# Two routers that transpose X itself, with the norm's weight and root moved behind the products

## The chip, the cores and the metric

The kernel runs on one core of one Trainium2 chip. The metric is the device time of one execution in microseconds. A profiled execution gives the trace from which the rows below are read.

## The reference

Two blocks follow each other on x, 256 tokens of 1024 features, all in fp32.

```python
# first block
mixed = gate_nsa * (o_nsa @ w_br_nsa) + gate_hg * (o_hg @ w_br_hg)
x = x + mixed @ w_out
h = rmsnorm(x, ffn_norm)                      # x / sqrt(mean(x^2) + eps) * ffn_norm
grp_logits = h @ w_grp + b_grp                # 4 groups
exp_logits = h @ w_rtr + b_rtr                # 32 experts, 8 in each group
# best group, its 2 best experts, weight softmax(top 2) * softmax(groups)[best]
x = x + sum_e combine[:, e] * ((silu(h @ w_gate[e]) * (h @ w_up[e])) @ w_down[e])   # d_ff 512
x = rmsnorm(x, final_norm)
# second block: mod = silu(c) @ w_ada + b_ada = sh1, sc1, g1, sh2, sc2, g2
x = x + g1 * (concat(attn_out, ssm_out) @ w_out_2)
h = rmsnorm(x, norm2_g) * (1 + sc2) + sh2
logits = h @ w_router_2 + b_router_2          # 32 experts, the 4 best, softmax over them
x = x + g2 * moe(h, w1_2, b1_2, w2_2, b2_2)   # d_ff 1024, clipped SwiGLU
return rmsnorm(x, final_g_2)
```

The expert weights are nearly all of the bytes: 32 experts of three 1024 x 512 matrices in the first mixture, 32 of 1024 x 2048 and 1024 x 1024 in the second.

## The kernel before, in words

The five engines run programs of their own that meet at semaphores. The program is cut into parts (`with nc.Block()`, line 557 for the first): at the end of a part every engine waits until all have reached it. One part holds the first block's token mixing and its router; the next is the first mixture; then come the second token mixing with its router, the second mixture, and the last norm.

All large weights go through one stream. SP issues them in 2 MB units (`load_unit`, line 248 in the first parts, line 1631 in the mixtures) into a ring of six slots, `ring`; two more units of each mixture go into tiles beside it (`aside`). The semaphore `units_used` counts the units that are done with, in their order, and SP waits for it before each load into a slot. TensorE raises it after the last product with a unit, or ScalarE does, after it has copied the result of an ada unit (words A0 to A11, slices of w_ada_2). What comes behind a waiting load in SP's queue waits too: `z_loads` (from line 1750), 22 small loads of SSM parameters, bias and norm rows for the second block, issued at the start of the first mixture's part and ahead of the first unit that this part loads.

`ORDER` is a hand-written list of words that every engine follows (`follow`), each doing its own share of a word; it ends in "Bh1 Bn L0 A11 T1 L1". In `Bn` TensorE multiplies with w_out, units K_OUT and K_OUT + 1 (line 1188), for two token tiles of 128 and two halves of 512 columns; VectorE adds each result to `X` (line 789). Then comes the router, with the class `Norm`: ScalarE squares X with a running sum (`act_squares`, line 365) and takes the root (line 370), VectorE forms root and weighted row (`dve_half`, line 348: X times root times norm weight, written transposed-ready into `hn`), TensorE transposes `hn` in eight pieces (`pe_tile`, line 391), ScalarE copies these to `hT` (line 379), TensorE multiplies with the router's weights (`pe_logits`, line 401) and adds the bias as a matmul with one row (line 402). VectorE's `choose` (lines 422 to 445) finds the experts. Tile 0's transposes stand between the products of tile 1; its logits (L0) come after the two slots of w_out have been given back (`pe.sem_inc(units_used, 2)`); then A11, and tile 1's transposes and logits.

The second router (`Out`, steps of `ORDER2`) does the same with `n3`: TensorE spreads scale and shift rows over the partitions (line 1885), then makes the products with the second unit of w_out_2 (`mix`, line 2149), tile by tile; VectorE multiplies each by the gate row g1 and adds it to X (`add_mixed`, line 2431); after all of them three slots are given back, and transposes and logits of both tiles follow. Just ahead of it stands the GLU step with its sigmoid on ScalarE (line 2274). ScalarE loads the router's weights and bias in `Bn` and in `Rows`.

`mixture` works on groups of four experts (first) or two (second), over capacity slots of 128 token columns. In each group TensorE gathers the tokens with a one-hot matrix: `gather`, line 1361, makes xg, transposed, in two PSUM banks, and ScalarE copies them in two instructions to `xgT` (`gather_kept`, line 1367). Then follow the up products (line 1425 in the first, line 1430 in the second mixture), the activation, transposes of hidden values, whose copies ScalarE makes (line 1514), and the down products (lines 1469 and 1473). ScalarE's program runs the next group's gather copies just ahead of the copies of hidden values. In the last group of the first mixture `prepare_pe` and `prepare_act` (lines 1912 to 1943) use TensorE and ScalarE between the products for the second block's parameters.

Of the kernel before, what the change touches and what calls it, by code (L numbers as in the profile page):

```python
# [7 lines left out]
ALU = mybir.AluOpType  # L8
# [6 lines left out]
EPS = 1e-6  # L15
# [65 lines left out]
def bass_block_pair(nc, A, out):  # L81

    top = ExitStack()
    with top:
# [40 lines left out]
        tied = sbuf(top, "tied", [128, NT, 72])  # L125
        ps = top.enter_context(nc.psum_tensor("ps", [128, 8, 512], F32))
# [16 lines left out]
        def rows(w, t0, t1, nt):  # L143
# [9 lines left out]
                "Bh0 Qt3 A10 SigN Qv3 Bh1 Bn L0 A11 T1 L1"  # L153
# [131 lines left out]
        class Norm:  # L285


            def __init__(self, tag, shift=None, gain=None):
                self.tag, self.shift, self.gain = tag, shift, grow[:] if gain is None else gain
                self.sum, self.squares = S(tag + "_added"), 0  # L290
                self.sq, self.sd, self.rt = S(tag + "_squares"), S(tag + "_variance"), S(tag + "_root")
                self.hn, self.tr, self.ev = S(tag + "_normed"), S(tag + "_transposed"), S(tag + "_hT")
# [16 lines left out]
            def dve_stats(self, v, link):  # L309
                for i in range(NT):  # L310
                    link(nc.vector.tensor_tensor_reduce(out=junk[:], in0=X[:, i, :], in1=X[:, i, :], scale=1.0,
                                                        scalar=0.0, op0=ALU.mult, op1=ALU.add,
                                                        accum_out=st[:, i:i + 1]))
                nc.vector.tensor_scalar(st[:, 2:4], st[:, 0:2], 1.0 / D, EPS, ALU.mult, ALU.add).then_inc(self.sd, 1)
                v.wait_ge(self.rt, 1)
                link(nc.vector.reciprocal(st[:, 4:6], st[:, 2:4]))

            def dve(self, v, link):
                self.dve_stats(v, link)
                for i in range(NT):  # L320
                    o = hn[:, i].rearrange("q t p -> q p t")
                    x = X[:, i, :].rearrange("q (p t) -> q p t", t=KC)
                    g = grow[:].rearrange("q (p t) -> q p t", t=KC)
                    ins = nc.vector.scalar_tensor_tensor(out=o, in0=x, scalar=st[:, 4 + i:5 + i], in1=g,
                                                         op0=ALU.mult, op1=ALU.mult)
                    if self.shift is not None:
                        link(ins)
                        b = self.shift.rearrange("q (p t) -> q p t", t=KC)
                        ins = nc.vector.tensor_tensor(o, o, b, ALU.add)
                    ins.then_inc(self.hn, 1)  # L330

            def dve_tile(self, v, link, i):

                self.dve_root(v, link, i)
                for b in range(2):
                    self.dve_half(v, link, i, b)

            def dve_root(self, v, link, i):
                v.wait_ge(self.rt, i + 1)
                link(nc.vector.reciprocal(st[:, 4 + i:5 + i], st[:, 2 + i:3 + i]))  # L340

            def dve_half(self, v, link, i, b):
                o = hn[:, i].rearrange("q t p -> q p t")
                x = X[:, i, :].rearrange("q (p t) -> q p t", t=KC)
# [14 lines left out]
            def act_squares(self, a, i, n, added, scratch):  # L359

                a.wait_ge(self.sum, added)
                w = D // n[1]
                c = slice(n[0] * w, n[0] * w + w)
                last = n[0] == n[1] - 1
                nc.scalar.activation(scratch[:, 0:w], X[:, i, c], ACT.Square, accum_out=st[:, i:i + 1]).then_inc(self.sd, 1)
                self.squares += 1
                a.wait_ge(self.sd, self.squares)
                if last:
                    first = K("eps") if n[1] == 1 else st[:, 7:8]
                    nc.scalar.activation(st[:, 2 + i:3 + i], st[:, i:i + 1], ACT.Sqrt, scale=1.0 / D, bias=first).then_inc(self.rt, 1)  # L370
                else:
                    nc.scalar.activation(st[:, 7:8], st[:, i:i + 1], ACT.Identity, scale=1.0 / D, bias=K("eps")).then_inc(self.sd, 1)
                    self.squares += 1
                    a.wait_ge(self.sd, self.squares)

            def act_hT_half(self, a, i, b, banks):

                a.wait_ge(self.tr, 2 * i + b + 1)
                nc.scalar.activation(hT[:, 4 * b:4 * b + 4, i * 128:i * 128 + 128],
                                     ps[:, banks[i][b], :].rearrange("p (t q) -> p t q", t=4), ACT.Copy).then_inc(self.ev, 1)  # L380

            def act_hT(self, a, i, banks):
                for b in range(2):
                    self.act_hT_half(a, i, b, banks)

            def pe_tile(self, pe, i, banks):

                for t in range(KC):
                    if t % 4 == 0:
                        pe.wait_ge(self.hn, 2 * i + t // 4 + 1)  # L390
                    ins = nc.tensor.transpose(ps[:, banks[i][t // 4], (t % 4) * 128:(t % 4) * 128 + 128], hn[:, i, t, :], ident)
                    if t % 4 == 3:
                        ins.then_inc(self.tr, 1)

            def pe_logits(self, pe, i, q_in, q_n, q_lg, wr, brow, nr, logits):

                pe.wait_ge(q_in, q_n)
                for t in range(KC):
                    if t % 4 == 0:
                        pe.wait_ge(self.ev, 2 * i + t // 4 + 1)  # L400
                    nc.tensor.matmul(ps[:, logits[i], 0:nr], hT[:, t, i * 128:i * 128 + 128], wr[:, t, :], start=t == 0, stop=False)
                nc.tensor.matmul(ps[:, logits[i], 0:nr], K("ones", 1), brow, start=False, stop=True).then_inc(q_lg, 1)

            def pe(self, pe):
                for t in range(KC):
                    for i in range(NT):
# [2105 lines left out]
```

## Time and profile before

| | |
|---|---|
| median of 3 runs | 1891.49 us (1890.41 to 1892.83) |
| span of the profiled execution | 1888.2 us |
| busy share of the span | PE 85%, PE weight load 41%, DVE 24%, ACT 13%, POOL 6% |
| DMA | 683.76 MB, mean 362 GB/s; SP's queue 87.3% of 16 engines' span |

The span is that of one profiled execution; it lies 3.3 us below the median of the runs. The busy share of PE counts pipelined matmuls and doesn't say that PE is at its peak. PEclk is the granted TensorE clock as a share of full speed.

### The profile page before, as it was taken

How to read it: one execution, taken by the hardware profiler on the slowest of the kernel's cores; microseconds unless marked ns; L12 is line 12 of the kernel's file. 1: busy time of each engine (PE TensorE's matmuls, PEld its weight loads, DVE VectorE, ACT ScalarE, POOL GpSimd, SP SyncE). 2: the span in 40 equal slices, each digit the busy share in tenths (PEclk: the TensorE clock that was granted, in tenths of full speed). 3: DMA queues.
4: the chain of work that ended last, by engine and by line, in shares of the span. 5: the costliest groups of instructions: out<-in, count | busy, mean ns of one | idle time of the engine just before them, and what ended most of it. 6: DMA issues, size and time to landing. Idle time of an engine off the chain costs nothing. (4 is left out here: it accounts for less than half of the span.)

```text
span 1888.2 us, 23754 instructions
## 1 busy us (share of the span) xinstructions
PE 1603.2 (85%) x9872; PEld 778.1 (41%) x9872; DVE 451.1 (24%) x751; ACT 254.9 (13%) x466; POOL 115.8 (6%) x267
## 2 busy tenths in 40 slices
PE   7999998676656768698899999889998899988897
PEld 6665545333323334474533333333333333333333
DVE  2632313110101101596422122121221212211122
ACT  3224222000000001214310000000000000000001
POOL 0030000793000000000000000000000000000000
PEclk9999998887788888898799999999999999999999
DMA  9656866999999999723588999999999999999995
GB/s 328 220 197 253 271 248 206 426 427 428 428 428 428 428 428 426 247 89 146 235 345 365 428 428 428 428 428 428 428 428 428 427 428 428 428 428 428 428 428 219
DMA packets 90559, 683.76 MB, mean 362 GB/s; under 512 B 18135, under 2 KB 21384, under 8 KB 53640
## 3 DMA queue, kind: packets, MB, share of 16 engines
q1 hardware_dynamic: 86466, 678.20, 87.3%
q10 hardware_dynamic: 4038, 4.79, 0.8%
q8 instruction: 40, 0.66, 0.1%
q14 instruction: 15, 0.12, 0.0%
HBM read 681.91 MB, written 1.05 MB: 362 GB/s over the span
## 5 line engine op out<-in xcount | busy, mean ns | idle before, releaser
L1430 PE MATMUL ps<-ring,hT 128*64 128x512 f32 x2048 | 466.3, 612 | 57.7 <-DMA ring<-in_w_dram 57.6
L1430 PEld LDWEIGHTS ps<-ring,hT 128*64 128x64 f32 x2048 | 159.4, 140 | 361.8 <-issue 360.1
L1425 PE MATMUL ps<-ring,hT 128*32 128x256 f32 x2048 | 161.6, 481 | 96.1 <-DMA ring<-in_w_up_dram 61.9
L1473 PE MATMUL ps<-ring,Wp 128*64 128x512 f32 x992 | 216.3, 594 | 14.3 <-ACT Wp L1514 14.3
L1425 PEld LDWEIGHTS ps<-ring,hT 128*32 128x32 f32 x2048 | 81.5, 133 | 177.1 <-issue 123.5
L1473 PEld LDWEIGHTS ps<-ring,Wp 128*64 128x64 f32 x992 | 69.9, 137 | 150.9 <-issue 133.0
L1564 DVE TENSOR_SCALAR Wp<-ps 128x1024 f32<-128x1024 f32 x16 | 19.6, 1225 | 462.9 <-PE ps L1430 462.9
L1507 ACT ACTIVATE mod<-Wp 128x1024 f32<-128x1024 f32 x16 | 17.0, 1061 | 794.9 <-DVE Wp L1564 794.9
L1002 PE MATMUL ps<-ring,hT 128*128 128x512 f32 (+1 forms) x288 | 120.8, 573 | 0.0
L1469 PE MATMUL ps<-ring,m_hidT 128*32 128x512 f32 x480 | 68.3, 720 | 31.0 <-DMA ring<-in_w_down_dram 31.0
L1002 PEld LDWEIGHTS ps<-ring,hT 128*128 128x128 f32 x288 | 53.4, 190 | 57.4 <-issue 55.8
L1578 DVE TENSOR_TENSOR hT<-ps,Wp 128x512 f32<-128x512 f32 x32 | 20.6, 686 | 231.9 <-PE ps L1473 231.9
L1491 PE MATMUL ps<-hT,mod 128*128 128x512 f32 x128 | 59.2, 605 | 12.8 <-DVE hT L1578 12.8
L1361 PEld LDWEIGHTS ps<-mod,hn 128*128 128x128 f32 x544 | 63.7, 196 | 13.4 <-issue 13.0
L1361 PE MATMUL ps<-mod,hn 128*128 128x128 f32 x544 | 66.9, 282 | 0.3 <-DVE mod L1353 0.3
L1560 DVE TENSOR_TENSOR m_hid<-m_sg,ps 128x512 f32<-128x512 f32 x8 | 8.5, 1067 | 234.8 <-PE ps L1425 234.8
L1367 ACT ACTIVATE hT<-ps 128x512 f32<-128x512 f32 x52 | 28.2, 595 | 204.8 <-PE ps L1361 204.8
L1584 DVE TENSOR_TENSOR X<-X,ps 128x512 f32<-128x512 f32 x64 | 43.9, 687 | 18.2 <-PE ps L1491 18.2
L1469 PEld LDWEIGHTS ps<-ring,m_hidT 128*32 128x32 f32 x480 | 16.8, 129 | 76.3 <-issue 45.1
L2065 PE MATMUL ps<-hT,ring 128*128 128x256 f32 x192 | 43.6, 386 | 0.0
L1491 PEld LDWEIGHTS ps<-hT,mod 128*128 128x128 f32 x128 | 23.0, 189 | 49.8 <-DVE hT L1578 25.1
L2065 PEld LDWEIGHTS ps<-hT,ring 128*128 128x128 f32 x192 | 36.6, 193 | 6.7 <-issue 1.8
(459 smaller groups left out, 1427.7 us busy)
## 6 DMA issues: line engine op xcount, KB each, us to landing
ring<-in_w_dram SPq DMA_DIRECT2D x190, 2048.0 KB, 17.1
ring<-in_w_gate_dram SPq DMA_DIRECT2D x32, 2048.0 KB, 19.2
ring<-in_w_up_dram SPq DMA_DIRECT2D x32, 2048.0 KB, 19.9
ring<-in_w_down_dram SPq DMA_DIRECT2D x30, 2048.0 KB, 21.2
ring<-in_w_in_dram SPq DMA_DIRECT2D x14, 2048.0 KB, 16.4
ring<-in_w_ada_dram SPq DMA_DIRECT2D x12, 2048.0 KB, 11.1
ring<-in_w_out_dram SPq DMA_DIRECT2D x4, 2048.0 KB, 16.6
Wp<-in_w_down_dram SPq DMA_DIRECT2D x2, 2048.0 KB, 11.0
```

The source lines that it names most:

```text
L1002: ins = nt.matmul(ps[:, 6 + m % 2, 0:width], hT[:, t, h * 128:h * 128 + 128], w[:, t, :], start=t == 0, stop=t == KC - 1)
L1361: ins = nc.tensor.matmul(ps[:, A0 + t // 4, (t % 4) * 128:(t % 4) * 128 + 128], hn[:, i, t, :], Pm[:, i, :], start=i == 0, stop=i == NT - 1)
L1367: ins = nc.scalar.activation(xgT[:, 4 * b:4 * b + 4, :].rearrange("p t c -> p (t c)"), ps[:, A0 + b, :], ACT.Copy)
L1425: ins = nt.matmul(ps[r:r + 32, u // 2, c:c + 256], xgT[:, t, x:x + 32], w[:, 512 * t:512 * t + 512].rearrange("q (p b s) -> q b p s", b=2, ...
L1430: ins = nt.matmul(ps[64 * e:64 * e + 64, b, :], xgT[:, 2 * u + t, 64 * e:64 * e + 64], w[:, c:c + 512], start=False, stop=u == 3 and t == ...
L1469: ins = nt.matmul(ps[r:r + 32, C0 + u, :], hidT[:, 2 * u + t % 2, x:x + 32], w[:, c:c + 512], start=t == 0, stop=t == 3, tile_position=(0, ...
L1473: ins = nt.matmul(ps[r, C0 + h, :], hidT[:, 4 * u + t, r], w[:, c:c + 512], start=u == 0 and t == 0, stop=4 * u + t == FT - 1, tile_positi ...
L1491: ins = nt.matmul(ps[:, (A0, C0)[i] + h, :], GT[:, i, :], y[:, 512 * h:512 * h + 512], start=True, stop=True)
L1564: nv.tensor_scalar(gm, ps[:, 0:2, :].rearrange("p b c -> p (b c)"), 7.0, None, ALU.min).then_inc(clip, 1)
L1578: nv.tensor_tensor(y[:, 512 * h:512 * h + 512], ps[:, C0 + h, :], gain[:, 512 * h:512 * h + 512], ALU.mult).then_inc(y_dve, 1)
L1584: ins = nv.tensor_tensor(X[:, i, c], X[:, i, c], ps[:, b + h, :], ALU.add)
L2065: ins = nt.matmul(ps[:, 5, 0:256] if n == 0 and cb else ps[:, 6 + n % 2, cb * 256:cb * 256 + 256], w[:, t, c:c + 128], hT[:, t, :], start= ...
```

## The change

Both routers no longer transpose a normed row, but X itself: `pe_turn` reads X with a step of eight elements, in groups of four transposes, as soon as the half of X that it needs has been added. To make this possible the products with w_out take the columns of every eight that belong to t = 0 to 3 or t = 4 to 7 (`part`), not the first or second 512. The router's weights are multiplied by the norm's weight once, on POOL (`weigh`); in the second block also by 1 + scale, and the shift's share of the logits is put into the bias by nine matmuls (18 instructions) in the first mixture's last group (`prepare_pe`, u == 4). The root, 1 / sqrt, and the bias enter in `choose`'s first step, one scalar_tensor_tensor in place of a copy. ScalarE writes the normed X without weight to `hn` (`act_normed`) for the gather. The norm's weight, and in the second mixture the shift, are put on the gathered columns, where they are per-partition operands: `gather_kept` becomes eight copies of 128 columns each; at the start of a mixture VectorE does four of the eight (`xg_dve`).

TensorE's order in `Bn` and `Out`: the transposes and logits of tile 0 and half of tile 1's transposes stand among the products of tile 1, ahead of the release of slots; A11 moves behind all logits. ScalarE's loads of the first router's weights move from `Bn` to `Gate`, and are of the norm's column in place of the row; those of the second router move to the head of `z_loads`. Four small DMAs of ScalarE (`prepare_act`) put the second norm's weight and shift into columns. In the second block the GLU step gives back three slots and `Out` one, in place of one and three; the spread of scale and shift rows goes away, that of g2 (mixture's gain) stays, behind the logits.

```diff
+    "Bh0 Qt3 A10 SigN Qv3 Bh1 Bn A11"
 FILL = [w for w in ORDER.split() if w[0] in "FA" and w[1].isdigit()]
...
+def part(self, ap, h):
+    return ap.rearrange("q (p t) -> q p t", t=KC)[:, :, 4 * h:4 * h + 4]
+
+def act_square(self, a, i, h, scratch):
+    a.wait_ge(self.sum, 2 * i + h + 1)
...
+def act_sqrt(self, a, i):
+    a.wait_ge(self.sd, self.squares)
+    nc.scalar.activation(st[:, 2 + i:3 + i], st[:, i:i + 1], ACT.Sqrt, scale=1.0 / D, bias=st[:, 7:8]).then_inc(self.rt, 1)
...
+def act_normed(self, a, i):
+    a.wait_ge(self.iv, i + 1)
+    nc.scalar.activation(hn[:, i].rearrange("q t p -> q p t"), X[:, i, :].rearrange("q (p t) -> q p t", t=KC), ACT.Copy,
+                         scale=st[:, 4 + i:5 + i])
+
+def act_turned(self, a, i, h, banks, xT):
+    a.wait_ge(self.tr, 2 * i + h + 1)
+    nc.scalar.activation(xT[:, 4 * h:4 * h + 4, i * 128:i * 128 + 128],
+                         ps[:, banks[i][h], :].rearrange("p (t q) -> p t q", t=4), ACT.Copy).then_inc(self.ev, 1)
+
+def pe_turn(self, pe, i, h, banks):
+    pe.wait_ge(self.sum, 2 * i + h + 1)
+    for t in range(4 * h, 4 * h + 4):
+        ins = nc.tensor.transpose(ps[:, banks[i][h], (t % 4) * 128:(t % 4) * 128 + 128],
+                                  X[:, i, :].rearrange("q (p t) -> q t p", t=KC)[:, t, :], ident)
+    ins.then_inc(self.tr, 1)
+
+def pe_logits(self, pe, i, h, q_lg, xT, wr, nr, logits):
+    pe.wait_ge(self.ev, 2 * i + h + 1)
+    for t in range(4 * h, 4 * h + 4):
+        ins = nc.tensor.matmul(ps[:, logits[i], 0:nr], xT[:, t, i * 128:i * 128 + 128], wr[:, t, :], start=t == 0, stop=t == KC - 1)
+    if h:
+        ins.then_inc(q_lg, 1)
+
...
-link(nv.tensor_copy(lgE[:, i, 0:nr], ps[:, logits[i], 0:nr]))
+link(nv.scalar_tensor_tensor(out=lgE[:, i, 0:nr], in0=ps[:, logits[i], 0:nr], scalar=st[:, 4 + i:5 + i], in1=bias,
+                             op0=ALU.mult, op1=ALU.add))
...
+return nc.gpsimd.tensor_tensor(wr, wr, bc(gcol[:, o:o + KC].rearrange("p (t n) -> p t n", n=1), [128, KC, nr]), ALU.mult)
...
+        a.dma_start(gcol[:, 0:KC], A["ffn_norm"][0].rearrange("(p t) -> p t", t=KC)).then_inc(q1_in, 16)
+        a.dma_start(wr1[:, :, 0:4], A["w_grp"][0].rearrange("(p t) n -> p t n", t=KC)).then_inc(q1_in, 16)
+        a.dma_start(wr1[:, :, 4:36], A["w_rtr"][0].rearrange("(p t) n -> p t n", t=KC)).then_inc(q1_in, 16)
+        a.dma_start(bias1[:, 0:4], A["b_grp"].to_broadcast([128, 4])).then_inc(q1_in, 16)
+        a.dma_start(bias1[:, 4:36], A["b_rtr"].to_broadcast([128, 32])).then_inc(q1_in, 16)
...
-        for i in range(NT):
-            for h in range(2):
-                for k in range(2):
-                    unit_arrived(pe, K_OUT + k)
-                    for c in range(4):
...
-                                        stop=k == 1 and c == 3)
-                if i or h:
-                    ins.then_inc(b_o, 1)
-                if i and h == 0:
-                    n1.pe_tile(pe, 0, N1_BANKS)
-        pe.wait_ge(b_o, 3)
...
+        def logits(i, h):
+            n1.pe_logits(pe, i, h, q1_lg, xT1, wr1, 36, N1_LOGITS)
+        for h in range(2):
+            mix(0, h, 0)
+            mix(0, h, 1)
+        mix(1, 0, 0)
+        n1.pe_turn(pe, 0, 0, N1_BANKS)
+        n1.pe_turn(pe, 0, 1, N1_BANKS)
+        mix(1, 0, 1)
+        pe.wait_ge(q1_w, 1)
+        logits(0, 0)
+        logits(0, 1)
+        mix(1, 1, 0)
+        n1.pe_turn(pe, 1, 0, N1_BANKS)
+        mix(1, 1, 1)
+        pe.wait_ge(b_o, 4)
         pe.sem_inc(units_used, 2)
-
-    def L(i):
-        n1.pe_logits(pe, i, q1_in, 64, q1_lg, wr1, brow1, 36, N1_LOGITS)
-
-    def T1(i):
-        n1.pe_tile(pe, i, N1_BANKS)
+        logits(1, 0)
+        n1.pe_turn(pe, 1, 1, N1_BANKS)
+        logits(1, 1)
...
+def xg_act(t):
+    src = ps[:, A0 + t // 4, (t % 4) * 128:(t % 4) * 128 + 128]
+    scale = gcol[:, gain0 + t:gain0 + t + 1]
+    if first:
+        return nc.scalar.activation(xgT[:, t, :], src, ACT.Copy, scale=scale)
+    return nc.scalar.activation(xgT[:, t, :], src, ACT.Identity, scale=scale, bias=gcol[:, 2 * KC + t:2 * KC + t + 1])
...
+
+    def column(o):
+        return bc(gcol[:, o + 4:o + 8].rearrange("p (t c) -> p t c", c=1), [128, 4, 128])
+    o = xgT[:, 4:8, :]
+    ins = nv.tensor_tensor(o, ps[:, A0 + 1, :].rearrange("p (t c) -> p t c", t=4), column(gain0), ALU.mult)
+    if not first:
+        link(ins)
+        ins = nv.tensor_tensor(o, o, column(2 * KC), ALU.add)
+    ins.then_inc(s("gathered_high"), 1)
...
-        for b in range(2):
-            ins = nc.scalar.activation(xgT[:, 4 * b:4 * b + 4, :].rearrange("p t c -> p (t c)"), ps[:, A0 + b, :], ACT.Copy)
+        for t in range(KC):
+            ins = xg_act(t)
...
+            gather_kept(a)
+            return
+        for t in range(3):
+            xg_act(t)
+        a.wait_ge(s("gathered_high"), 1)
+        xg_act(3).then_inc(xg_kept, 1)
...
+sp.dma_start(wr2, A["w_router_2"][0].rearrange("(p t) n -> p t n", t=KC)).then_inc(q2_in, 16)
+sp.dma_start(bias2, A["b_router_2"].to_broadcast([128, 32])).then_inc(q2_in, 16)
...
+g.wait_ge(f_col, 64)
+ng.tensor_copy(shw[:], bc(gcol[:, 2 * KC:3 * KC].rearrange("p (t c) -> p t c", c=1), [128, KC, 128])).then_inc(f_rows, 1)
+g.wait_ge(f_ada, 5)
+link(weigh(g, wr2, 32, KC))
...
+elif u == 4:
+    pe.wait_ge(q2_in, 32)
+    pe.wait_ge(f_rows, 2)
+    pe.wait_ge(f_adak, 7)
+    for t in range(KC):
+        nt.matmul(ps[:, 3, 0:32], shw[:, t, :], wr2[:, t, :], start=t == 0, stop=False)
+    nt.matmul(ps[:, 3, 0:32], K("ones", 1), bias2[0:1, :], start=False, stop=True).then_inc(f_ada, 1)
...
+    for o, j in ((KC, 8), (KC, 9), (2 * KC, 6), (2 * KC, 7)):
+        c = 64 * (j % 2)
+        a.dma_start(gcol[c:c + 64, o:o + KC], modrow[0:128:32, j, :].rearrange("g (p t) -> g p t", t=KC)).then_inc(f_col, 16)
...
-            ins = nt.matmul(ps[:, MIX[i][h], :], src[:, c, i * 128:i * 128 + 128], unit(K_OUT2 + 2 * k)[:, c, h * 512:h * 512 + 512],
+            ins = nt.matmul(ps[:, MIX[i][h], :], src[:, c, i * 128:i * 128 + 128], n3.part(unit(K_OUT2 + 2 * k)[:, c, :], h),
...
-        pe.sem_inc(units_used, 1)
+        pe.sem_inc(units_used, 3)
...
-        spread_mod_pe(pe, 1, 0, k_sp, SPREAD)
         unit_arrived(pe, K_OUT2 + 2)
-        for i in range(NT):
-            for h in range(2):
-                mix(i, 1, ssT, h).then_inc(g_o, 1)
+
+        def logits(i, h):
+            n3.pe_logits(pe, i, h, q2_lg, hT, wr2, 32, N3_LOGITS)
+        for h in range(2):
+            mix(0, 1, ssT, h).then_inc(g_o, 1)
+        mix(1, 1, ssT, 0, (0, 1))
+        n3.pe_turn(pe, 0, 0, N3_BANKS)
+        n3.pe_turn(pe, 0, 1, N3_BANKS)
+        mix(1, 1, ssT, 0, (2, 3)).then_inc(g_o, 1)
+        logits(0, 0)
+        logits(0, 1)
+        mix(1, 1, ssT, 1, (0, 1))
+        n3.pe_turn(pe, 1, 0, N3_BANKS)
+        mix(1, 1, ssT, 1, (2, 3)).then_inc(g_o, 1)
         pe.wait_ge(g_o, 4)
-        pe.sem_inc(units_used, 3)
-        pe.wait_ge(k_ad, 4)
-        for i in range(NT):
-            n3.pe_tile(pe, i, N3_BANKS)
-            n3.pe_logits(pe, i, q2_in, 160, q2_lg, wr2, brow2, 32, N3_LOGITS)
+        pe.sem_inc(units_used, 1)
+        logits(1, 0)
+        n3.pe_turn(pe, 1, 1, N3_BANKS)
+        logits(1, 1)
+        pe.wait_ge(q2_bias, 128)
+        pe.wait_ge(n3.ev, 4)
         spread_mod_pe(pe, 1, 1, k_sp, SPREAD)
...
-        spread_mod_act(a, (mod2[:, 0:2 * D],), 0, k_sp, k_ad, SPREAD)
...
+        sq = wf[:, 3072:3584]
+        n3.act_square(a, 0, 0, sq)
+        n3.act_square(a, 0, 1, sq)
+        n3.act_sqrt(a, 0)
+        n3.act_turned(a, 0, 0, N3_BANKS, hT)
+        n3.act_turned(a, 0, 1, N3_BANKS, hT)
+        n3.act_square(a, 1, 0, sq)
+        n3.act_normed(a, 0)
+        n3.act_turned(a, 1, 0, N3_BANKS, hT)
+        n3.act_square(a, 1, 1, sq)
+        n3.act_turned(a, 1, 1, N3_BANKS, hT)
+        n3.act_sqrt(a, 1)
+        n3.act_normed(a, 1)
+        spread_mod_act(a, (mod2[:, 0:D],), 0, k_sp, k_ad, SPREAD)
...
+            t = grow[:, 512 * h:512 * h + 512].rearrange("q (p t) -> q p t", t=4)
+            x = n3.part(X[:, i, :], h)
             v.wait_ge(g_o, 2 * i + h + 1)
-            link(nv.tensor_tensor(grow[:, c], ps[:, MIX[i][h], :], mod[:, D + 512 * h:D + 512 * h + 512], ALU.mult))
-            nv.tensor_tensor(X[:, i, c], X[:, i, c], grow[:, c], ALU.add).then_inc(n3.sum, 1)
-        for h in range(2):
-            add_mixed(0, h)
+            link(nv.tensor_tensor(t, ps[:, MIX[i][h], :].rearrange("q (p t) -> q p t", t=4), n3.part(mod[:, D:2 * D], h), ALU.mult))
+            nv.tensor_tensor(x, x, t, ALU.add).then_inc(n3.sum, 1)
+        add_mixed(0, 0)
+        add_mixed(0, 1)
+        n3.dve_root(v, 0)
         add_mixed(1, 0)
-        v.wait_ge(k_ad, 4)
-        n3.dve_root(v, link, 0)
-        n3.dve_half(v, link, 0, 0)
+        choose(v, link, 0, False, 4, N3_LOGITS, bias2, q2_lg, q2_ex)
         add_mixed(1, 1)
-        n3.dve_half(v, link, 0, 1)
-        n3.dve_tile(v, link, 1)
-        for i in range(NT):
-            choose(v, link, i, False, 4, N3_LOGITS, q2_lg, q2_ex)
+        n3.dve_root(v, 1)
+        choose(v, link, 1, False, 4, N3_LOGITS, bias2, q2_lg, q2_ex)
```

The order on ScalarE and VectorE in the first router's `Bn` is that shown for the second.

## Rows read from the trace of the kernel before

**Rows 1.** The page's 40 equal slices of the span, what the DMA engines moved:
```profile
GB/s 328 220 197 253 271 248 206 426 427 428 428 428 428 428 428 426 247 89 146 235 345 365 428 428 428 428 428 428 428 428 428 427 428 428 428 428 428 428 428 219
```

**Rows 2.** Waits of PE, and of SP (295 to 345): total us, times, longest:
```profile
PE ps L1425 <- DMA ring<-in_w_up_dram: 61.9, 14, 8.6
PE ps L1430 <- DMA ring<-in_w_dram: 57.6, 28, 2.7
...
PE ps L1469 <- DMA ring<-in_w_down_dram: 31.0, 7, 5.2
...
SPq L248 <- PEq L1196: 31.5, 1, 31.5
SPq L557 <- PEq L557: 7.4, 1, 7.4
```

**Rows 3.** Timeline, first router and one mixture stretch: start, length, instructions; idle before:
```profile
288.68 1.04 PE L391 MATMUL ps<-CS,hn 128*128 128x128 f32 x8
...
289.55 7.03 PE L1188 MATMUL ps<-ring,hT 128*128 128x512 f32 x16
...
296.89 1.95 PE L401 MATMUL ps<-junk,hT 128*128 128x36 f32 x16 [0.30 <-PE ps L1188]
...
297.08 4.42 SPq L248 DMA_DIRECT2D ring<-in_w_up_dram  x2
...
713.14 3.83 PE L1425 MATMUL ps<-ring,hT 128*32 128x256 f32 x64
```

**Rows 4.** Timeline of SP at the start of the first mixture:
```profile
311.31 0.41 SPq L1753 DMA_DIRECT2D Bn<-in_ssm_b_re_dram  x1
311.76 3.52 SPq L1753 DMA_DIRECT2D Bn<-in_ssm_b_im_dram  x1
...
324.10 0.90 SPq L1631 DMA_DIRECT2D ring<-in_w_up_dram  x2
```

**Rows 5.** Timeline of the second router, to the first expert products:
```profile
901.62 0.84 ACT L2274 ACTIVATE Wp<-ps,VT 128x256 f32<-128x256 f32 x2 [2.61 <-PE ps L2173]
...
903.67 15.70 PE L2149 MATMUL ps<-ring,Wp 128*128 128x512 f32 x32
...
932.96 0.19 DVE L422 COPY lgE<-ps 128x32 f32<-128x32 f32 x1 [3.39 <-PE ps L402]
...
934.94 0.19 DVE L445 TENSOR_TENSOR sel<-tied,above 128x32 f32<-128x32 f32 x1
...
944.85 7.09 PE L1430 MATMUL ps<-ring,hT 128*64 128x512 f32 x32
```

**Rows 6.** Windows: us, busy PE PEld DVE ACT POOL, PEclk, DMA share, GB/s:
```profile
300.00:305.00 5.00, 4.36 (x66) 3.79 (x57) 4.19 (x20) 1.36 (x3) 0.00 (x0) 1.00 0.98 416
905.00:906.00 1.00, 1.00 (x3) 0.37 (x2) 0.00 (x0) 0.92 (x2) 0.00 (x0) 0.50 1.20 508
994.00:996.00 2.00, 2.00 (x12) 0.57 (x8) 0.00 (x0) 0.00 (x0) 0.00 (x0) 1.00 0.00 0
```

**Rows 7.** Two lines' weight loads: ns min/median/max, first and last start:
```profile
L1918 PEld LDWEIGHTS ps<-CS,mod x16: 307/330/333, 727.9 to 731.4; 1*128 1x128 f32 x16
...
L401 PEld LDWEIGHTS ps<-junk,hT x64: 186/192/333, 296.9 to 931.8; 128*128 128x128 f32 x64
```

**Rows 8.** VectorE's groups by line, 904 to 936: busy us, mean ns; idle before:
```profile
L2431 DVE TENSOR_TENSOR grow<-ps,mod 128x512 f32<-128x512 f32 x4 | 2.8, 688 | 10.0 <-PE ps L2149 10.0
```

**Rows 9.** Timeline of ScalarE, last group of the second mixture:
```profile
1856.11 1.09 ACT L1367 ACTIVATE hT<-ps 128x512 f32<-128x512 f32 x2 [1.45 <-PE ps L1361]
...
1858.20 1.09 ACT L1514 ACTIVATE Wp<-ps 128x512 f32<-128x512 f32 x2 [1.01 <-PE ps L1442]
```

**Rows 10.** ScalarE's groups by line: busy us, mean ns of one; idle before:
```profile
L815 ACT ACTIVATE modrow<-ps 128x128 f32<-128x128 f32 x12 | 3.3, 278 | 12.0 <-PE ps L971 12.0
...
L2274 ACT ACTIVATE Wp<-ps,VT 128x256 f32<-128x256 f32 x4 | 1.7, 472 | 3.2 <-PE ps L2173 3.2
...
L1937 ACT ACTIVATE mod<-ps 128x256 f32<-128x256 f32 x4 | 1.5, 387 | 18.6 <-PE ps L1912 18.6
```

More of the change, by code:

```diff
@@ L285, in bass_block_pair, with __init__ @@
         class Norm:
[L288 to L292, printed above, removed]
+            def __init__(self, tag, raw=False):
+                self.tag = tag
+                self.squares = 0
+                if raw:
+                    self.sum, self.iv = S(tag + "_added"), S(tag + "_inverse")
+                else:
+                    self.sq = S(tag + "_squares")
+                    self.hn = S(tag + "_normed")
+                self.sd, self.rt = S(tag + "_variance"), S(tag + "_root")
+                self.tr, self.ev = S(tag + "_transposed"), S(tag + "_hT")
             def act_root(self, a):
@@ L386, in pe_tile @@
[L386 to L402, printed above, removed]
@@ L404, in pe @@
-            def pe(self, pe):
-                for t in range(KC):
-                    for i in range(NT):
-                        pe.wait_ge(self.hn, i + 1)
-                        ins = nc.tensor.transpose(ps[:, t // 2, (t % 2) * 256 + i * 128:(t % 2) * 256 + i * 128 + 128],
-                                                  hn[:, i, t, :], ident)
-                    if t % 2 == 1:
-                        ins.then_inc(self.tr, 1)
-        def choose(v, link, i, first, topk, logits, q_lg, q_ex):
+            def act_sqrt(self, a, i):
+                a.wait_ge(self.sd, self.squares)
+                nc.scalar.activation(st[:, 2 + i:3 + i], st[:, i:i + 1], ACT.Sqrt, scale=1.0 / D, bias=st[:, 7:8]).then_inc(self.rt, 1)
@@ L415, in choose @@
+            def pe_logits(self, pe, i, h, q_lg, xT, wr, nr, logits):
[4 more added lines that the diff above has]
+                    ins.then_inc(q_lg, 1)
+        def choose(v, link, i, first, topk, logits, bias, q_lg, q_ex):
             nv = nc.vector
@@ L1195, in Bn, with mix @@
-                    pe.wait_ge(b_o, 3)
+                    def mix(i, h, k):
+                        unit_arrived(pe, K_OUT + k)
+                        for c in range(4):
+                            if i == 0 and h == 0:
+                                pe.wait_ge(b_tk, 2 * k + c // 2 + 1)
+                            ins = nt.matmul(ps[:, 4 + 2 * i + h, :], hT[:, 4 * k + c, i * 128:i * 128 + 128],
+                                            n1.part(unit(K_OUT + k)[:, c, :], h), start=k == 0 and c == 0, stop=k == 1 and c == 3)
+                        if k:
+                            ins.then_inc(b_o, 1)
```

212 lines of the change are left out of this document (84 added, 128 removed).

## Prediction

> **What bounds the kernel now.** I read the slices of the page first. Through both expert mixtures the DMA engines move 426 to 428 GB/s, slice after slice, and less in the token-mixing stages ahead of each [rows 1]. In the mixtures TensorE waits for weights [rows 2]; there nothing counts but the date at which the stream of weights becomes dense. That date is set where a router stands between the two kinds of stage (slices 7, and 20 to 22), so of each router I asked with the finer windows and the timeline what ends the hole in the stream.
>
> First hole: the ring of six slots is full, and SP waits 31.5 us for the two slots of w_out [rows 2], which TensorE gives back after its last product with w_out; that ends at 296.58, and two loads go out at once, a third near 301.5 [rows 3]. Then SP waits 7.4 us more, to 309, for all engines to reach the end of this part of the program [rows 2]: a barrier, set by the first router's end. Behind it SP has the 22 small loads of z_loads. The three 2 MB units take 14.7 us at 428 GB/s, to about 312. The first of two equal small loads is issued in 0.41 us, its twin in 3.52 us [rows 4]: the queue is full and moves only as the units ahead drain. After it SP issues the rest, and the first expert unit that keeps the stream dense goes out at 324.10. So two dates stand against each other, the barrier at 309 and the drain at 312; the drain is later, and the chain is release, three units, z_loads, stream.
>
> Second hole: all eight early units are loaded long before they are used; the router ends at 935.13, the same barrier follows, and the stream is dense again when the first expert products, 944.85 to 951.94, free slots [rows 5]. TensorE paces the first group a while longer: the DMA engines stand idle once more, 994 to 996 us [rows 6]. What moves 951.94 moves the end.
>
> **First router.** VectorE loses the weighted norm and TensorE the bias matmuls, all behind the release. But on TensorE, ahead of the release, there now stand the logits of tile 0, 16 instructions in 1.95 us [rows 3], and 12 transposes instead of 8. A transpose took 1.04 / 8 = 0.13 us. The new ones read X with a step of 32 bytes. The nearest row is the one matmul that loads its weights with that step: 330 ns a load against 192 ns for the contiguous load of the logits [rows 7], a factor of 1.7. I take it: 0.22 us each. The other bound is no loss, 0.13 us. The release comes 1.95 + 12 x 0.22 - 1.04 = 3.6 us later (2.5 at the other bound). The products with w_out now read pieces of 16 bytes; I cost that at nothing: the L1425 matmuls, which read pieces of 8 bytes, need 3.83 us for 64, four side by side [rows 3], so 0.24 us for 256 columns against 0.44 for 512. The factor 1.7 would cost 20 us here; that row excludes it.
>
> The Trainium skill (Advanced Engine Details and Errata, SBUF Cachelines) says that two reads must fall into one 16-byte line for full speed. The new transposes have one read in a line, the products four; by that rule the first pay and the second do not, and the total below stays; without it the total is the other bound's.
>
> z_loads gains two loads, the second router's weights and its bias row: 144 KB ahead of all others in the queue, 0.34 us at 428 GB/s, at most the 2.7 us that two loads of many small pieces could hold the queue. I take 0.5 us. The barrier does not bind: from the release, one addition, four transposes, their copy and half the logits follow (0.7 + 0.9 + 0.55 + 0.98 and hand-overs, to 303.7), then the choice; it would have to last 12 us to hold SP past the drain, which is now at 316. The last slot of the three is freed by ScalarE after unit A11, which moves behind all logits, by the steps of the second router below to about 306; the two units ahead occupy the engines until 310, so it costs nothing. Stream of the first mixture: +3.6 + 0.5 = +4.1 us (3.0 at the other bound).
>
> ScalarE's five router loads move from Bn to Gate (issues of 0.4 to 0.5 us as in rows 4, some 2.5 us). TensorE works two steps behind ScalarE's copies there, each step of 16 matmuls 7 us long, and covers it; without that cover it costs 2.5 us. The multiplication of the weights on POOL lies more than 100 us ahead of its use.
>
> **Second router.** Before, TensorE spread the norm rows first and began the products at 903.67; ScalarE's last sigmoid ended at 902.46 [rows 5], so the products now start at about 902.55. They took 15.70 us for 32, 0.49 each, with the granted clock at 0.50 around 905 [rows 6], the 1.2 GHz level, after a pause and thin matmuls. The thin ones are gone, so I take the 0.44 of the first router (7.03 / 16, rows 3): 14.1 us. In between stand the logits of tile 0, 1.95, and 12 transposes, 2.7. The products end at 921.2, against 919.4. Then, one behind the other: multiply and add, two operations of 0.69 [rows 8], 1.4; four transposes, 0.9; their copy, 0.55; half the logits, 8 instructions, 0.98; choose, 2.2 (932.96 to 935.13, rows 5); hand-overs of 0.1 each, 0.5. Sum 6.5, end 927.8 against 935.13: -7.3 us. ScalarE's square, root and normed copy of tile 1 and the spread end beside it, at about 928. GLU and w_out slots are freed 18 us earlier, and their loads move to 901.7 to 921, but units that wait unused for 20 us cost and gain nothing.
>
> **The gathered columns.** Two copies of 512 elements, 1.09 us in all [rows 9], become eight of 128 with norm weight (first mixture) and norm weight and shift (second) as per-partition operands. 128 elements from PSUM take 278 ns, and with such an operand 256 elements take 472 instead of 387, 85 ns more [rows 10]; copies in a row overlap, and I take 100 ns off each for it (two of 512 elements need 1.09 together, rows 9). So eight take 8 x 0.26 + 0.1 = 2.2 us with one operand. With two, bounds 2.2 (the second is free) and 2.9 (it costs the same); I take 2.9.
>
> The Trainium skill (ScalarE: Activation LUTs, What ACT_TABLE_LOAD costs) gives about 93 ns for each such operand; by it the second copy is 3.0 us. No run here shows two operands.
>
> In the loop of the second mixture, ScalarE idles 1.01 us between these copies and the next ones, which TensorE's down products wait for [rows 9]: 2.9 - 1.09 = 1.8 us later, of which 1.0 is covered and 0.8 is not. That counts where TensorE sets the pace, in the first group (0.8) and behind the last load (0.8); between, TensorE waits for DMA 57.6 us in all [rows 2] and hides it. In the first mixture its waits, 61.9 us and more, hide the 1.1 us a group. At the start of each mixture VectorE does half of the columns: two operations in the second mixture, 2 x 0.69 + 0.1, then one more copy of ScalarE, 0.45: 1.95 us instead of 1.09, +0.85. In the last group of the first mixture the new bias matmuls (18 instructions, about 2.2 us) stand in TensorE's wait for the last weights, 5.2 us.
>
> **Sum.** First mixture +4.1. Second: -7.3 + 0.85 + 0.8 = -5.65, at the end +0.8. Together -0.75 us on a span of 1888.2, which lies 3.3 us below the median of the runs, 1891.49; I put the same distance on top: **1890.7 us**. With the strided transposes at full speed: 3.0 - 8.8 + 1.65 + 0.8 = -3.4, 1888.1.
>
> **Rivals.** (1) The later release does not reach the stream: if the barrier and SP's issuing, not the drain, set 324.10, the first term is about 0 and the sum -4.9, 1886.6; with unslowed transposes also -6.4, 1885. For it: SP does issue without pause from 315.3 to 324.1. Against: the 3.52 us stall, which ends just after the units' 312. (2) Slower: TensorE's clock falls in the interleaved stretch, between transposes and thin logits. If it falls for the last half of the products, 16 of them take 0.44 us more, 7 us, at the first router alone +6.3 net, 1897.8; it decides from about 4.5 us of lost time, ten products at the 1.2 GHz level. For it: 0.50 at 905. Against: the clock stands at 1.00 from 300 to 305, where TensorE did only logits, ada products and transposes [rows 6]. The Trainium skill (TensorE: Matmul & The Clock Gate, Part 4) holds that transposes do not count as busy in the same way; the 1.00 of that stretch speaks against it. (3) The change does not do what it says: something other than the router's tail, such as ScalarE's normed copies or a late wait, holds the second start near 945. Then the first term stays alone, +4 to +6: 1896. Little speaks for it; the chain's links are all in the rows.
>
> **Numbers.** Forecast 0.58, its own range 1888 to 1893; (1) 0.23; (2) 0.13; (3) 0.06. Below 0.2% (3.8 us, about what a measurement of this kernel can tell from no change) lie (1) and little of the forecast: faster 0.25. Slower: (2) and (3), less a little: 0.17. Same 0.58. The range of 8 in 10 takes in (1) and the near part of (2): 1885.5 to 1896.
>
> **What will show it.** Right: SP's release load near 300 instead of 297.1; the stream of the first mixture about 4 us later; the second router's last VectorE step near 928 and 938 for the first expert product; two copies of 1.09 turned into about 2.9 us; the four-transpose group at 0.9. Wrong: a transpose at 0.13, a clock below 1.00 between 285 and 300 or 903 and 921, or the first dense load still at 324.

## The result, and the profile after

The changed kernel takes 1896.24 us in the median of 6 runs (1894.35 to 1898.45), the kernel before 1890.23 in the same comparison: a ratio of 1.0033, 95% interval 1.0023 to 1.0043. It is slower by 6.0 us, where 0.75 us less was forecast. The span of the profiled execution is 1894.4 us, against 1888.2: 6.2 more.

Where these 6.2 us arise is read from the dates of the same events in the two timelines, in us from the start:

| event | before | after | later by |
|---|---|---|---|
| SP's first load into a slot of w_out | 296.70 | 299.11 | 2.4 |
| first load of the dense stream | 324.10 | 326.65 | 2.55 |
| last up products of the first mixture begin | 741.50 | 745.17 | 3.7 |
| last addition of the first mixture ends | 772.15 | 783.68 | 11.5 |
| ScalarE's last sigmoid ahead of the second router ends | 902.46 | 914.92 | 12.5 |
| the second router's choice ends | 935.13 | 939.28 | 4.15 |
| first expert products of the second mixture begin | 944.85 | 949.60 | 4.75 |
| last down products begin | 1859.34 | 1865.74 | 6.4 |

The first router, timeline of the changed kernel (it answers to [rows 3] and [rows 4]):

```profile
285.41 1.05 PE L357 MATMUL ps<-CS,X 128*128 128x128 f32 x8
...
289.73 1.87 PE L364 MATMUL ps<-wrt,W 128*128 128x36 f32 x16
...
294.95 0.60 PE L357 MATMUL ps<-CS,X 128*128 128x128 f32 x4
...
299.11 0.33 SPq L251 DMA_DIRECT2D ring<-in_w_gate_dram  x1
...
310.11 0.41 SPq L1770 DMA_DIRECT2D Bn<-in_ssm_b_re_dram  x1
310.57 6.76 SPq L1770 DMA_DIRECT2D Bn<-in_ssm_b_im_dram  x1
...
326.65 0.90 SPq L1642 DMA_DIRECT2D ring<-in_w_up_dram  x2
```

The reader is to see the interleaved logits and transposes ahead of the release, and the same stall of one small load behind it: it starts earlier, since the barrier now falls at 307, and ends later, at 317.3 in place of 315.3.

The step that was not foreseen stands in the last group of the first mixture. Waits of PE from 700 to 790 us (total, times, longest), and the timeline there, both of the changed kernel:

```profile
PE ps L1946 <- POOL shw L1831: 7.7, 1, 7.7
PE ps L1430 <- DMA ring<-in_w_gate_dram: 3.9, 1, 3.9
PE ps L1474 <- DMA ring<-in_w_down_dram: 3.6, 1, 3.6
```

```profile
721.69 1.14 ACTq L1970 DMA_DIRECT2D gcol<-modrow  x1
...
722.86 1.69 ACTq L1970 DMA_DIRECT2D gcol<-modrow  x3
...
755.03 1.09 PE L1455 MATMUL ps<-CS,m_Pg 128*64 128x128 f32 x16 [1.82 <-ACT hT L1230]
...
762.55 1.04 POOL L1831 COPY shw<-gcol 128x1024 f32<-128x1024 f32 x1 [318.04 <-DMA gcol<-modrow]
763.84 3.59 PE L1946 MATMUL ps<-wrt,shw 128*128 128x32 f32 x16 [7.72 <-POOL shw L1831]
767.37 0.63 PE L1947 MATMUL ps<-rbias,CS 1*128 1x32 f32 x2
767.93 5.29 PE L1474 MATMUL ps<-ring,m_hidT 128*32 128x512 f32 x32
...
774.17 3.64 PE L1474 MATMUL ps<-ring,m_hidT 128*32 128x512 f32 x32
```

TensorE is done with line 1455 at 756.1 and stands for 7.72 us ahead of the new bias matmuls. They wait for POOL's copy of the shift columns, and POOL waits for four small loads that ScalarE issued from 721.69 on: the copy starts 41 us after the first issue. The down products behind it find their weights long there: the second half of them waited 5.2 us for DMA before [rows 2], and waits for none now. So 11.8 us of wait and matmuls (756.1 to 767.9) took the place of 5.2 us of wait, and the lag grew from 3.7 to 11.5 us. The remaining 1.1 us of the growth are TensorE's wait for ScalarE's eight copies ahead of line 1455, 1.82 us in place of 0.74. In the kernel before:

```profile
750.28 1.09 PE L1450 MATMUL ps<-CS,m_Pg 128*64 128x128 f32 x16 [0.74 <-ACT hT L1367]
...
761.16 5.12 PE L1469 MATMUL ps<-ring,m_hidT 128*32 128x512 f32 x32 [5.18 <-DMA ring<-in_w_down_dram]
```

The second router gives 8.3 us back: from the sigmoid's end to the choice's end 24.36 us (914.92 to 939.28) in place of 32.67. Its timeline, and windows over it (us, busy PE PEld DVE ACT POOL, PEclk, DMA share, GB/s), answer to [rows 5] and [rows 6]:

```profile
915.02 8.82 PE L2182 MATMUL ps<-ring,Wp 128*128 128x512 f32 x20 [0.97 <-ACT Wp L2318]
...
923.68 1.04 PE L357 MATMUL ps<-CS,X 128*128 128x128 f32 x8
...
935.07 1.88 PE L364 MATMUL ps<-wrt,hT 128*128 128x32 f32 x8 [0.69 <-ACT hT L351]
...
939.09 0.19 DVE L401 TENSOR_TENSOR sel<-tied,above 128x32 f32<-128x32 f32 x1
...
949.60 7.09 PE L1435 MATMUL ps<-ring,hT 128*64 128x512 f32 x32 [0.93 <-ACT hT L1231]
```

```profile
285.00:290.00 5.00, 5.00 (x22) 2.85 (x20) 0.00 (x0) 1.08 (x2) 0.00 (x0) 1.00 0.00 0
290.00:295.00 5.00, 5.00 (x24) 3.08 (x24) 3.56 (x17) 2.97 (x4) 0.00 (x0) 1.00 0.01 2
295.00:300.00 5.00, 4.85 (x21) 2.62 (x20) 1.20 (x4) 0.78 (x2) 0.00 (x0) 1.00 0.00 0
...
920.00:925.00 5.00, 5.00 (x19) 2.61 (x19) 1.76 (x4) 2.37 (x7) 0.00 (x0) 1.00 1.01 416
925.00:930.00 5.00, 5.00 (x27) 3.32 (x26) 3.00 (x11) 2.61 (x6) 0.00 (x0) 1.00 1.03 442
930.00:935.00 5.00, 3.85 (x20) 2.27 (x18) 1.76 (x4) 2.77 (x6) 0.00 (x0) 1.00 1.00 428
935.00:937.00 2.00, 1.93 (x12) 1.87 (x12) 0.16 (x1) 1.77 (x3) 0.00 (x0) 0.54 0.94 393
```

The products now start 0.1 us after the sigmoid, and the clock stands at full speed through the interleaved stretch. It falls behind it, after thin logits with pauses between them: the last eight logits, from 935.07 on, took 1.88 us at a granted clock of 0.54.

### The profile page after: what moved, and what is told of

It is laid out like the page before. It is cut to its first block and busy times, and to the rows that moved or that the text cites. A ratio compares the mean times of both kernels' runs of the same rounds, so it can differ in the third digit from the quotient of the medians.

```text
span 1894.4 us, 23910 instructions
## 1 busy us (share of the span) xinstructions
PE 1597.2 (84%) x9874; PEld 778.8 (41%) x9874; DVE 441.1 (23%) x743; ACT 298.0 (16%) x618; POOL 117.9 (6%) x270
## 3 DMA queue, kind: packets, MB, share of 16 engines
HBM read 681.43 MB, written 1.05 MB: 360 GB/s over the span
## 5 line engine op out<-in xcount | busy, mean ns | idle before, releaser
L1430 PEld LDWEIGHTS ps<-ring,hT 128*32 128x32 f32 x2048 | 85.9, 134 | 179.3 <-issue 131.2
L1474 PE MATMUL ps<-ring,m_hidT 128*32 128x512 f32 x480 | 62.8, 670 | 19.9 <-DMA ring<-in_w_down_dram 19.9
L1231 ACT ACTIVATE hT<-ps,gcol 128x128 f32<-128x128 f32 x132 | 48.0, 467 | 29.4 <-PE ps L1366 29.1
L1230 ACT ACTIVATE hT<-ps,gcol 128x128 f32<-128x128 f32 x68 | 18.5, 381 | 176.5 <-PE ps L1366 176.5
```

Of the source, the lines that this page charges most:

```text
L1231: return nc.scalar.activation(xgT[:, t, :], src, ACT.Identity, scale=scale, bias=gcol[:, 2 * KC + t:2 * KC + t + 1])
L1430: ins = nt.matmul(ps[r:r + 32, u // 2, c:c + 256], xgT[:, t, x:x + 32], w[:, 512 * t:512 * t + 512].rearrange("q (p b s) -> q b p s", b=2, ...
L1474: ins = nt.matmul(ps[r:r + 32, C0 + u, :], hidT[:, 2 * u + t % 2, x:x + 32], w[:, c:c + 512], start=t == 0, stop=t == 3, tile_position=(0, ...
```

## The experiments

All edits are made to the changed kernel, and each is compared with the kernel before on the same chip. Its median there was 1889.76 us for the first four runs and 1889.73 for the last three; beside the changed kernel it was 1890.23, so the differences from the changed kernel below carry some 0.5 us.

**Early columns.** ScalarE issues the four loads ahead of the last group, not inside it.

```diff
+def columns_act(a):
+    a.wait_ge(f_rows, 1)
+    for o, j in ((KC, 8), (KC, 9), (2 * KC, 6), (2 * KC, 7)):
+        c = 64 * (j % 2)
+        a.dma_start(gcol[c:c + 64, o:o + KC], modrow[0:128:32, j, :]...).then_inc(f_col, 16)
...
 with a.Fori(0, n_groups - 1 if first else n_groups) as p:
     main[4](a, p, p)
+also("columns_act", a)
 if first:
     main[4](a, n_groups - 1, n_groups - 1, beside["prepare_act"])
```

> ScalarE issues the four loads of norm weight and shift into columns before the first mixture's last group, near 703 us, not inside it, near 722. Theory A (the wait for these columns is what was lost): TensorE's 7.7 us wait ahead of the 18 bias matmuls goes away, the end of the first mixture moves from 782 to about 775, and the time falls from 1896.2 to about 1888.5. Theory B (the matmuls' own 4.2 us and their low clock are the loss): at most 3.5 us come back, 1893 or more. Theory C (the small loads land only when the stream of weights thins out, near 762, however early they are issued): no change, 1896.

Measured: 1887.10 us, ratio to before 0.9986 (0.9977 to 0.9995), 9.1 us under the changed kernel. Its timeline in the last group:

```profile
699.25 2.85 ACTq L1985 DMA_DIRECT2D gcol<-modrow  x4
...
741.28 1.04 POOL L1832 COPY shw<-gcol 128x1024 f32<-128x1024 f32 x1 [297.64 <-DMA gcol<-modrow]
...
752.87 1.97 PE L1947 MATMUL ps<-wrt,shw 128*128 128x32 f32 x16
...
762.80 6.51 PE L1474 MATMUL ps<-ring,m_hidT 128*32 128x512 f32 x32 [3.04 <-DMA ring<-in_w_down_dram]
```

Theory A holds; B, with at most 3.5 us, and C fall: the loads take 42 us, about as before (41), but start 22 us sooner, and TensorE finds the columns there. TensorE waits for weights again, so the wait for columns was the loss. The matmuls take 1.97 us, not 3.59: after the idle time the clock in the changed kernel had been at 0.50 (764 to 768 us).

**No bias step.** The 18 matmuls are left out, so the second router lacks the shift's share of its logits; with them goes TensorE's wait for the columns, and ScalarE makes another small copy in place of the bias's.

```diff
 elif u == 4:
     pe.wait_ge(q2_in, 32)
-    pe.wait_ge(f_rows, 2)
     pe.wait_ge(f_adak, 7)
-    for t in range(KC):
-        nt.matmul(ps[:, 3, 0:32], shw[:, t, :], wr2[:, t, :], start=t == 0, stop=False)
-    nt.matmul(ps[:, 3, 0:32], K("ones", 1), bias2[0:1, :], start=False, stop=True).then_inc(f_ada, 1)
+    pe.sem_inc(f_ada, 1)
```

> Leaves out the 18 matmuls that put the shift's share into the second router's bias, and with them TensorE's wait; ScalarE makes one small copy in place of the bias's. A: the matmuls themselves are hidden in TensorE's wait for the last weights, so the time is within 1 us of the run with early columns, 1888 to 1888.5. B: the matmuls cost 4 us themselves, so this one is about 4 us faster than the run with early columns.

Measured: 1887.28 us, ratio 0.9989 (0.9980 to 0.9998), equal to the early columns. The matmuls are hidden, as the forecast had it; theory B falls.

**Logits behind the release.** In the first router alone.

```diff
 mix(1, 0, 1)
-pe.wait_ge(q1_w, 1)
-logits(0, 0)
-logits(0, 1)
 mix(1, 1, 0)
 n1.pe_turn(pe, 1, 0, N1_BANKS)
 mix(1, 1, 1)
 pe.wait_ge(b_o, 4)
 pe.sem_inc(units_used, 2)
+pe.wait_ge(q1_w, 1)
+logits(0, 0)
+logits(0, 1)
```

VectorE's second addition for tile 1 moves ahead of its choice for tile 0.

> First router only: the logits of tile 0 stand behind the release of w_out's two slots, and VectorE adds the last half before it chooses for tile 0. A (the date of the release sets the first mixture's stream): the release comes 1.9 us earlier, near 297.2, the first unit of the dense stream near 324.8 in place of 326.65, the first mixture's products 1.9 us earlier, time 1894.3. Rival (the barrier or SP's issuing sets that date): the unit stays near 326.65 and the time at 1896.

Measured: 1895.42 us, ratio 1.0028 (1.0017 to 1.0038): 0.8 us under the changed kernel, less than the 1.9 expected and no larger than the runs' spread, so the time decides nothing. The dates speak for A: the release came 2.1 us sooner (296.97) and the first dense load 2.4 (324.24). Why so little was left at the end is shown in part. In the last group TensorE waited 8.92 us for the columns in place of 7.72, and the first mixture ended 2.2 us sooner; the first expert products came 2.5 us sooner (947.13), but the second mixture, in which nothing was edited, took 917.66 us from there to its last down products in place of 916.14. That part stays open.

**Plain gather.** The second mixture copies the gathered columns in two instructions, without norm weight and shift.

```diff
-for t in range(KC):
-    ins = xg_act(t)
+for b in range(2):
+    ins = nc.scalar.activation(xgT[:, 4 * b:4 * b + 4, :]..., ps[:, A0 + b, :], ACT.Copy)
```

> Second mixture only: the gathered columns are copied as before, two copies of 512, without norm weight and shift, which are left out. A (the eight copies cost where TensorE sets the pace: at the start, in the first group and behind the last load): 0.6 + 0.9 + 0.7 = 2.2 us come back, 1894.0. Rival (all of them are hidden): 1896.

Measured: 1892.90 us, ratio 1.0016 (1.0007 to 1.0025), 3.3 us under the changed kernel, where theory A expected 2.2 and the rival nothing. By the dates, 1.5 of it belong to the copies inside the mixture: from the first expert products to the last down products 914.64 us, against 916.14 in the changed kernel and 914.49 before. The start shows no gain (10.8 us from choice to products, against 10.3), since the gather matmuls took 6.58 us there, against 5.28; the rest lies ahead of the second mixture, where nothing was edited.

**Shift first.** The four loads are issued at the same place, in another order, and POOL's copy waits for two of them.

```diff
-for o, j in ((KC, 8), (KC, 9), (2 * KC, 6), (2 * KC, 7)):
+for o, j in ((2 * KC, 6), (2 * KC, 7), (KC, 8), (KC, 9)):
     c = 64 * (j % 2)
-    a.dma_start(gcol[c:c + 64, o:o + KC], ...).then_inc(f_col, 16)
+    a.dma_start(gcol[c:c + 64, o:o + KC], ...).then_inc(f_shift if j < 8 else f_col, 16)
...
-g.wait_ge(f_col, 64)
+g.wait_ge(f_shift, 32)
 ng.tensor_copy(shw[:], ...)
 g.wait_ge(f_ada, 5)
+g.wait_ge(f_col, 32)
 link(weigh(g, wr2, 32, KC))
```

> The changed kernel with the four column loads in the other order, the shift's two ahead of the norm weight's two and with a semaphore of their own; POOL's copy waits for the shift's alone (128 pieces of 32 bytes in place of 256), issued at the same place near 722 us. In three traces so far POOL's copy came 39 to 42 us after the first issue. Theory P (beside the weight stream the small loads advance piece by piece, so the time goes with the pieces): POOL's copy comes some 20 us after the issue, near 742, TensorE's wait is gone and the time is that of the early columns, 1887. Theory Q (a fixed delay behind what is already queued): the copy stays near 762, time 1896.

Measured: 1888.41 us, ratio 0.9989 (0.9980 to 0.9998). POOL's and ScalarE's timeline:

```profile
719.18 1.14 ACTq L1971 DMA_DIRECT2D gcol<-modrow  x1
720.36 1.69 ACTq L1971 DMA_DIRECT2D gcol<-modrow  x3
...
742.25 1.04 POOL L1831 COPY shw<-gcol 128x1024 f32<-128x1024 f32 x1 [297.65 <-DMA gcol<-modrow]
...
761.31 0.62 POOL L411 TENSOR_TENSOR wrt<-wrt,gcol 128x256 f32<-128x256 f32 x1 [18.03 <-DMA gcol<-modrow]
```

Two loads are there after 23.1 us, the other two after 42.1. Theory Q falls: beside the weight stream each load of 64 pieces takes about 10 us, and half of the loads about half of the time. The run halves loads and pieces together; that the pieces set the pace is seen from the packets of ScalarE's queue in the changed kernel (packets, MB, share of 16 engines; first from 718 to 765 us, then from 735 to 740):

```profile
q10 hardware_dynamic: 272, 0.01, 0.3%
...
q10 hardware_dynamic: 36, 0.00, 0.4%
```

The 272 packets carry the 256 pieces. Each of the five stretches of 5 us from 735 to 760 has 36 of them: the queue moves at an even pace and doesn't pause from load to load. Theory P holds.

**Both edits.** Early columns and logits behind the release.

> Early columns and the logits of tile 0 behind the release together. If the two losses are independent, 1.9 us below the early columns: 1885.2, the first dense unit near 323.5. If the second was already covered elsewhere: 1887.

Measured: 1884.28 us, ratio 0.9973 (0.9963 to 0.9984), 2.8 us under the early columns alone, where 1.9 was expected. The first dense load goes out at 323.96, 1.6 us before that of the early columns (325.54). With the wait for columns gone, the earlier release counts.

**Slots apart.** Early columns; all products with the first unit of w_out come first, and their slot is freed alone.

```diff
+elif i and h:
+    ins.then_inc(units_used, 1)          # in mix, last product with the first unit
...
+for i in range(NT):
+    for h in range(2):
+        mix(i, h, 0)
+mix(0, 0, 1)
+mix(0, 1, 1)
+n1.pe_turn(pe, 0, 0, N1_BANKS)
+mix(1, 0, 1)
+n1.pe_turn(pe, 0, 1, N1_BANKS)
+mix(1, 1, 1)
 pe.wait_ge(b_o, 4)
-pe.sem_inc(units_used, 2)
+pe.sem_inc(units_used, 1)
```

All logits and tile 1's transposes follow behind it; VectorE's order is that of the logits behind the release.

> Early columns, and in the first router TensorE makes all products with the first unit of w_out, frees its slot, then those with the second; all logits stand behind the second release. The first slot is free near 281 instead of 298, so the three 2 MB units no longer pass in one piece behind the release. If the drain of these units sets the first dense unit: it moves from 325.5 to about 321, where the barrier near 307 and SP's issuing bound it, and the time is 1883 to 1884. Rival (the barrier already bounds): as with both changes, 1885.

Measured: 1880.70 us, ratio 0.9956 (0.9942 to 0.9970): 9.0 us faster than the kernel before and 15.5 than the changed one. SP's timeline:

```profile
265.75 15.80 SPq L251 DMA_DIRECT2D ring<-in_w_gate_dram  x2
...
295.93 7.82 SPq L251 DMA_DIRECT2D ring<-in_w_up_dram  x2
...
306.59 0.33 SPq L1763 DMA_DIRECT2D wrt<-in_w_router_dram  x1
...
310.21 1.32 SPq L1773 DMA_DIRECT2D Bn<-in_ssm_b_im_dram  x1
...
320.25 0.90 SPq L1644 DMA_DIRECT2D ring<-in_w_up_dram  x2
```

The slot's load goes out at 281.5 (265.75 + 15.80), the stall of the small load shrinks from 6.76 to 1.32 us, and the dense stream starts at 320.25, 5.3 us before that of the early columns (325.54). Part of this is the logits' place, which this run shares with the one before; against that run the load comes 3.7 us sooner and the time is 3.6 us less, and these belong to the slot that is freed by itself. The drain had set the date. This version beats both kernels.

## Why the prediction was wrong

**The failed step** is the last sentence of the part on the gathered columns: "the new bias matmuls (18 instructions, about 2.2 us) stand in TensorE's wait for the last weights, 5.2 us". The matmuls' own price was right at full clock (1.97 and 0.40 us in the early columns; 3.59 and 0.63 in the changed kernel), and so was their cover (the run without them is no faster). What failed is that their inputs were taken as given. The matmuls wait for POOL's copy, POOL for four loads which ScalarE issues in the same group; this chain lies in the diff, and it was not priced. In the trace it made the changed kernel 7.8 us later (3.7 to 11.5); the three runs that take the wait away (early columns, no bias step, shift first) are 9.1, 9.0 and 7.8 us faster than the changed kernel. Without it the time is 1887.1, within the range of 8 in 10 (1885.5 to 1896) and just below the forecast's own (1888 to 1893). Against the kernel before that is 2.7 us less: nearer to the sum with transposes at full speed, 3.4 less, than to the forecast's 0.75.

**The first router** was forecast at +4.1 us, +3.0 at the other bound. The release came 2.4 us later, the first dense load 2.55, the last group 3.7. The mechanism (release, three units, small loads, stream) was right, as the two runs with an earlier release show. The term that was off is the transpose: 1.05 / 8 = 0.13 us, not 0.22, which the prediction itself had named as a sign of being wrong. The two loads that z_loads gained were put at 0.5 us; between release and first dense load 0.14 were added. The 20 us named for slowed products are twice what 32 of them give (32 x 0.44 x 0.7 = 9.9); that they are not slowed was right, 3.60 / 8 = 0.45 us each.

Transposes' weight loads in the kernel before, which read contiguously, and in the changed one, which read with a step of 32 bytes (ns min/median/max):

```profile
L391 PEld LDWEIGHTS ps<-CS,hn x32: 138/141/230, 288.2 to 928.1; 128*128 128x128 f32 x32
...
L357 PEld LDWEIGHTS ps<-CS,X x32: 185/189/254, 285.0 to 934.0; 128*128 128x128 f32 x32
```

The single load takes 189 ns in place of 141, but eight transposes take 1.05 us in place of 1.04: eight loads of 189 ns one behind the other would be 1.5 us, so they overlap, and the longer load doesn't show in the total. The rule of the Trainium skill (Advanced Engine Details and Errata, SBUF Cachelines), by which these reads pay, agrees with the load, 189 against 141 ns, but not with the time of the group, on which the sum rests. The factor 1.7 set loads of a one-partition operand with that step (330 ns) against the logits' loads (192). Why the former take 330 ns stays open: neither the step alone (189 ns from 128 partitions) nor the single partition alone (182 ns at line 1912, read contiguously) does it.

The growth from 2.55 to 3.7 us within the first mixture belongs to this one trace. Four runs have the same first router (early columns, no bias step, plain gather, shift first); in them the first dense load goes out at 325.47 to 327.34 and the last up products begin at 741.69 to 743.67, which is 0.2 to 2.2 us behind the trace of the kernel before. The term of the first mixture is known no better than to some 2 us.

**The second router** was forecast at -7.3 us and gave -8.3; the early columns (905.68 to 930.08) and slots apart (899.05 to 923.46) repeat it with 24.4 us each. The excess comes from the same transposes: 16 of them at 0.09 less are 1.4 us. The last eight logits took 0.9 of it back, 1.88 us in place of 0.98, at the lowered clock. In two runs (logits behind the release, plain gather) they took 1.08 and the stretch 23.6 us; there the gather's matmuls behind it took 6.6 us in place of 5.3, so nothing was won.

**The gathered columns**: +0.85 us forecast at the start, 0.6 measured (10.32 us from choice to products, 9.72 before), though with the gather's clock in it; 0.8 in the first group and 0.8 at the end forecast, 1.65 together measured (4.75 to 6.4), and the plain gather takes 1.5 of it back. In the second mixture the eight copies take 2.90 us, the value taken; with one operand, in the first mixture, they take 2.17 (line 1230), so the second operand costs 91 ns a copy:

```profile
1861.82 2.90 ACT L1231 ACTIVATE hT<-ps,gcol 128x128 f32<-128x128 f32 x8 [1.45 <-PE ps L1366]
```

**What was in no term**: 0.9 us between the end of the first mixture and the sigmoid. That stretch takes 130.31 us before, 131.24 after, 130.50 with early columns and 131.23 with slots apart, so its spread from run to run is as large; the change does not explain it.

**The rivals.** (1) falls: the release came 2.4 us later and the first dense load 2.55, although the barrier fell 2.2 us sooner (309.12 to 306.95). (2) falls: the clock was 1.00 from 285 to 300 and from 920 to 935; it fell only behind the products. (3) falls: the second start follows the router's end. The loss came from a wait that no rival named; that the measured 1896 is the number of rival (3) is chance.

Sum by the dates: 3.7 + 7.8 + 0.95 - 8.3 + 0.6 + 1.65 = 6.4 us at the last down products, 6.2 at the span's end.

## What to carry to other kernels

When new work is put into a wait of an engine, follow every semaphore that it waits for back to its source, and price that chain too: here two matmul groups of 2.4 us were hidden, and the small loads behind their operand cost 8 to 9. A small load beside a dense stream is issued as early as its data allow; here its price went with the number of its pieces. Where a stream restarts behind a release, free each slot by itself, as early as the order of the products permits.

## What was not expected of the hardware

Four loads between on-chip tiles, 8 KB in 256 pieces of 32 bytes, took 41 to 42 us beside a weight stream of some 420 GB/s, and 128 of the pieces 23.1 us; the loads advanced at about 64 pieces in 10 us. The Trainium skill (DMA: Bandwidth & Descriptors, Queues, rings and completion order) says that each DMA engine takes turns between its queues, a packet at a time; a time that grows with the pieces agrees with that, but no run here shows the turns themselves.

Weight loads of transposes that read with a step of 32 bytes took 189 ns, contiguous ones 141; eight of the transposes took 1.05 us against 1.04, so the longer load did not show.
